# Expert stage with slot experts in a row: a third split buffer pair kept to the end, inner layers ahead of casts, casts on ScalarE, routing put in another order

## The diff under test

- **Casts.** `by_scalar` gives ACT all casts of the expert stage but f1(0) and f2(0). New on ACT are dn(1), f2(2), dn(2), all three of 3, of 4 and of 15: twelve in each stage.
- **Buffer pairs.** `three(i, part)` lets f1 and f2 use the third pair from f2(2) to f2(15); before, it was from f1(2) to f2(14). The down chunks may use it up to dn(15), before up to dn(13).
- **Inner layers.** On ACT the tanh of i's front stands ahead of the cast of f2(i+1), on DVE hidden(i) ahead of the split of f2(i+1). For i = 15 cast and split of dn(15) stand ahead of yC's copies and of hidden(15).
- **Routing.** On PE ranks come ahead of front(1), combine and the first gathers into the middle of u(1), then weights(0), gathers in lots of 6 and 6 instead of 4, 4 and 4. On DVE gate_part(0) and up_part(0) move ahead of the second maximum, X's low half behind it, split dn(0) ahead of gate_part(1). On ACT the second exponential stands ahead of dn(0)'s cast, and the gathered copies come in other lots.

```diff
@@ -389,7 +389,7 @@
         first_of = {q: min(i for i in range(N_EXP) if SEQ[i][0] == "ABC"[q]) for q in range(3)}
-        by_scalar = lambda name, i: not dense(i) or (name, i) in (("f1", 1), ("f2", 1), ("dn", 0), ("f1", 2))
+        by_scalar = lambda name, i: i > 0 or name == "dn"
         split_no = {}
@@ -911,7 +911,7 @@
 
-                three = lambda i: (0, 1, 2) if 2 <= i < N_EXP - 1 else (0, 1)
+                three = lambda i, part: (0, 1, 2) if i > 2 or (i, part) == (2, 1) else (0, 1)
 
@@ -925,12 +925,12 @@
                     if dense(i):
-                        columns(("g", l, i), [(0, HID, ("moe_w_gate_2", l, who, 0, KT))], slots=three(i),
+                        columns(("g", l, i), [(0, HID, ("moe_w_gate_2", l, who, 0, KT))], slots=three(i, 0),
                                 scalar=by_scalar("f1", i), mid=first)
...
                             job()
-                        columns(("u", l, i), [(0, HID, ("moe_w_up_2", l, who, 0, KT))], slots=three(i),
+                        columns(("u", l, i), [(0, HID, ("moe_w_up_2", l, who, 0, KT))], slots=three(i, 1),
                                 scalar=by_scalar("f2", i), mid=second)
@@ -943,7 +943,7 @@
                         w_h, w_l = (a.rearrange("p (k n) -> p k n", k=half) for a in next_split(
-                            eng, parts, (("gu1", l, i), ("gu", l, i))[c], CW, three(i), by_scalar(("f1", "f2")[c], i)))
+                            eng, parts, (("gu1", l, i), ("gu", l, i))[c], CW, three(i, c), by_scalar(("f1", "f2")[c], i)))
                         noted(("f1", "f2")[c], i)
@@ -970,8 +970,9 @@
                     tiles_ = next_split(eng, [(0, None, ("moe_w_down_2", l, whose(i), 0, CT))], end, CW,
-                                        (0, 1) if i >= N_EXP - 2 else (0, 1, 2) if i else (0, 1), by_scalar("dn", i))
+                                        (0, 1, 2) if i else (0, 1), by_scalar("dn", i))
                     noted("dn", i)
+                    assert i < N_EXP - 2 or split_slot[-1] < 2
                     return tuple(a.rearrange("p (k n) -> p k n", k=CT) for a in tiles_)
@@ -1035,13 +1036,17 @@
 
+                def first_gathers():
+
+                    combine()
+                    gathers(0, 4)
+
                 front(0, logits, None, (counts,))
-                front(1, ranks, lambda: gathers(0, 4))
-                combine()
-                gathers(4, 8)
+                ranks()
+                front(1, None, first_gathers)
                 weights(0)
-                gathers(8, 12)
-                down(0, lambda: gathers(12, 16))
+                gathers(4, 10)
+                down(0, lambda: gathers(10, 16))
 
@@ -1606,17 +1611,17 @@
                 high("f2", 1)
-                gate_of(1)
-                high("dn", 0)
                 eng.wait_ge(rt_arg2, nth(ac, rt_arg2))
...
                 eng.wait_ge(rt_exp2, own(rt_exp2))
+                high("dn", 0)
+                gate_of(1)
+                copy_out(("ct", l), comT, S, part=N_EXP)
                 gathered(0, 4)
-                copy_out(("ct", l), comT, S, part=N_EXP)
-                gathered(4, 8)
                 pair_weights(0)
-                gathered(8, 16)
+                gathered(4, 10)
                 high("f1", 2)
+                gathered(10, 16)
                 high("f2", 2)
@@ -1629,12 +1634,14 @@
                 for i in range(2, N_EXP):
-                    high("f2", i + 1)
+                    if i == N_EXP - 1:
+                        high("dn", i)
                     if not dense(i):
...
                         eng.wait_ge(s_tanh, own(s_tanh))
+                    high("f2", i + 1)
                     for q in range(3):
@@ -1644,7 +1651,8 @@
                                 eng.wait_ge(y_high, own(y_high))
-                    high("dn", i)
+                    if i < N_EXP - 1:
+                        high("dn", i)
                     if not dense(i):
@@ -2421,10 +2429,6 @@
                 split("f1", 1)
-                for t in range(T):
-                    eng.wait_ge(xh_ready, nth(ve, xh_ready))
-                tt(XHL[:, 1, :], X[:, :, :].rearrange("p t d -> p (t d)"), XHL[:, 0, :], ALU.subtract).then_inc(xl_ready, 1)
-                split("f2", 1)
                 eng.wait_ge(*filled_at(("rk", l)))
@@ -2435,11 +2439,33 @@
                 ins.then_inc(sel_ready, 1)
+                split("f2", 1)
+
+                def gate_part(i):
+
+                    h = hid[nth_dense[i] % 2]
+                    eng.wait_ge(g_tanh, nth(ve, g_tanh))
+                    eng.wait_ge(*filled_at(("g", l, i)))
+                    stt(h, h, 1.0, banks[items[("g", l, i)][0]][:, :], ALU.add, ALU.mult).then_inc(*empties(("g", l, i)))
+                    eng.wait_ge(*emptied_at(("g", l, i)))
+
+                def up_part(i):
+
+                    h = hid[nth_dense[i] % 2]
+                    eng.wait_ge(*filled_at(("u", l, i)))
+                    tt(h, h, banks[items[("u", l, i)][0]][:, :], ALU.mult).then_inc(*empties(("u", l, i)))
+                    eng.wait_ge(*emptied_at(("u", l, i)))
+
+                gate_part(0)
+                up_part(0)
                 stt(EM, o1, NEG, EM, ALU.mult, ALU.add).then_inc(ve_done, 1)
...
                 eng.wait_ge(rt_arg2, own(rt_arg2))
+                for t in range(T):
+                    eng.wait_ge(xh_ready, nth(ve, xh_ready))
+                tt(XHL[:, 1, :], X[:, :, :].rearrange("p t d -> p (t d)"), XHL[:, 0, :], ALU.subtract).then_inc(xl_ready, 1)
                 eng.wait_ge(rt_exp, nth(ve, rt_exp))
@@ -2520,21 +2531,21 @@
 
-                gate_part(0)
-                up_part(0)
+                split("dn", 0)
                 gate_part(1)
-                split("dn", 0)
                 eng.wait_ge(*emptied_at(("ct", l)))
...
                 for i in range(1, N_EXP):
-                    split("f2", i + 1)
+                    if i == N_EXP - 1:
+                        split("dn", i)
                     if i == 1:
...
                         hidden(i)
+                    split("f2", i + 1)
                     for q in range(3):
```

More of the change, by code:

```diff
@@ L2461, in moe @@
                 eng.wait_ge(combine_ready, own(combine_ready))
-                def gate_part(i):
-                    h = hid[nth_dense[i] % 2]
-                    eng.wait_ge(g_tanh, nth(ve, g_tanh))
-                    eng.wait_ge(*filled_at(("g", l, i)))
-                    stt(h, h, 1.0, banks[items[("g", l, i)][0]][:, :], ALU.add, ALU.mult).then_inc(*empties(("g", l, i)))
-                    eng.wait_ge(*emptied_at(("g", l, i)))
                 def hidden(i):
@@ L2486, in hidden @@
                     weighed(i)
-                def up_part(i):
-                    h = hid[nth_dense[i] % 2]
-                    eng.wait_ge(*filled_at(("u", l, i)))
-                    tt(h, h, banks[items[("u", l, i)][0]][:, :], ALU.mult).then_inc(*empties(("u", l, i)))
-                    eng.wait_ge(*emptied_at(("u", l, i)))
                 def weighed(i):
```

## The computation

```python
def hierarchical_moe(x, w_grp, b_grp, w_rt, b_rt, w_gate, w_up, w_down):
    p_grp = jax.nn.softmax((x @ w_grp + b_grp).astype(jnp.float32), axis=-1)
    g = jnp.argmax(p_grp, axis=-1)
    w_g = jnp.max(p_grp, axis=-1)
    logits_all = jnp.einsum('bsd,gde->bsge', x, w_rt) + b_rt
    logits = jnp.take_along_axis(logits_all, g[..., None, None], axis=2)[..., 0, :]
    top_val, top_idx = lax.top_k(logits, TOPK_IN_GROUP)             # 2 of the group's 4 experts
    w_e = jax.nn.softmax(top_val, axis=-1) * w_g[..., None]
    expert_id = g[..., None] * EXPERTS_PER_GROUP + top_idx
    combine = jnp.sum(jax.nn.one_hot(expert_id, N_EXPERTS) * w_e[..., None], axis=2)
    ...
        h = jax.nn.silu(einsum('sd,edf->sef', xs, w_gate)) * einsum('sd,edf->sef', xs, w_up)
        return einsum('sef,efd->sd', h * cs[..., None], w_down)
```

## Where the time went without the edit

| | us |
|---|---|
| median of 3 runs | 1573.45 (1571.62 to 1573.88) |
| profiled execution | 1572.79 |
| its span | 1571.0 |
| PE busy | 1411.9 (90%) |
| DVE busy | 1193.0 (76%) |
| ACT busy | 483.1 (31%) |
| mean granted clock | 0.955 |

### Profiler output for the unedited kernel

How to read it: one execution, slowest core, us unless ns; L and a number is a source line. 1 busy time by engine, 2 the same in 40 slices (tenths; PEclk the granted TensorE clock), 3 DMA queues, 4 the chain that set the end, 5 groups by cost and what they waited for, 6 DMA issues and landing times.

```text
span 1571.0 us, 23870 instructions
## 1 busy us (share of the span) xinstructions
PE 1411.9 (90%) x9796; PEld 1280.4 (82%) x9796; DVE 1193.0 (76%) x1517; ACT 483.1 (31%) x812; POOL 23.2 (1%) x49
## 2 busy tenths in 40 slices
PE   6899999997899999998999889988779888899885
PEld 5889889997889989998996788876669777797664
DVE  6798799686798899686668876777576688667775
ACT  3422320123222320122016141266210553315641
POOL 0000100000000000001000000000000000000000
PEclk9999999998999999998998999999979998999998
DMA  6434744533434534435440334598635214358870
GB/s 235 140 105 159 254 135 145 178 115 118 156 109 161 198 125 161 161 110 182 135 161 1 108 135 137 189 302 284 213 125 181 98 56 147 117 168 273 286 267 27
DMA packets 205963, 249.72 MB, mean 159 GB/s; under 512 B 5738, under 2 KB 191210, under 8 KB 205856
## 3 DMA queue, kind: packets, MB, share of 16 engines
q1 hardware_dynamic: 199968, 226.61, 43.9%
q0 software_dynamic: 5072, 18.73, 3.3%
q10 hardware_dynamic: 816, 2.87, 0.5%
HBM read 246.09 MB, written 2.10 MB: 158 GB/s over the span
## 4 chain that ended last, share of the span: by engine, by line
PE 57%; DVE 25%; ACT 7%; DMA 6%; issue 3%; SPq 0%; DVEq 0%; ACTq 0%
PE bank L435 37%; DVE wL L1723 8%; DMA ring<-in_moe_w_up 6%; PE bank L1009 4%; PE bank L630 3%; DVE wH L1721 3%; ACT wH L1582 3%; DVE proj L1896 2%; PE bank L953 1%; DVE work L1915 1%; PE bank L748 1%; PE bank L466 1%; DVE work L1950 1%; PE bank L990 1%; PE bank L454 1%
## 5 line engine op out<-in xcount | busy, mean ns | idle before, releaser
L435 PE MATMUL bank<-hH,wH 128*128 128x256 f32 x1648 | 485.7, 295 | 33.7 <-DVE wL L1723 17.6
L435 PE MATMUL bank<-hL,wH 128*128 128x256 f32 x1648 | 474.3, 288 | 0.0
L435 PE MATMUL bank<-hH,wL 128*128 128x256 f32 x1648 | 473.8, 288 | 0.0
L1723 DVE TENSOR_TENSOR wL<-ring,wH 128x2048 fp32r<-128x2048 f32 x184 | 419.8, 2281 | 41.3 <-ACT wH L1582 36.2
L435 PEld LDWEIGHTS bank<-hH,wH 128*128 128x128 f32 x1648 | 324.7, 197 | 44.9 <-DVE wL L1723 37.7
L435 PEld LDWEIGHTS bank<-hL,wH 128*128 128x128 f32 x1648 | 324.9, 197 | 0.7
L435 PEld LDWEIGHTS bank<-hH,wL 128*128 128x128 f32 x1648 | 324.3, 197 | 0.0
L1721 DVE CAST wH<-ring 128x2048 fp32r<-128x2048 f32 x138 | 168.5, 1221 | 40.7 <-PE bank L435 29.7
L435 PE MATMUL bank<-wH,hH 128*128 128x256 f32 (+1 forms) x400 | 114.7, 287 | 3.1 <-DVE hL L2071 3.1
L435 PE MATMUL bank<-wL,hH 128*128 128x256 f32 (+1 forms) x400 | 113.0, 283 | 0.0
L435 PE MATMUL bank<-wH,hL 128*128 128x256 f32 (+1 forms) x400 | 113.0, 283 | 0.0
(11 more groups left out here) (438 smaller groups left out, 2165.0 us busy)
## 6 DMA issues: line engine op xcount, KB each, us to landing
ring<-in_w_gate SPq DMA_DIRECT2D x40, 1024.0 KB, 5.2
ring<-in_w_in SPq DMA_DIRECT2D x34, 1024.0 KB, 5.3
ring<-in_moe_w_down SPq DMA_DIRECT2D x32, 1024.0 KB, 4.9
ring<-in_moe_w_gate SPq DMA_DIRECT2D x40, 512.0 KB, 4.0
ring<-in_moe_w_up SPq DMA_DIRECT2D x40, 512.0 KB, 5.1
ring<-in_moe_w_gate SPq DMA_DIRECT2D x12, 1024.0 KB, 5.4
ring<-in_moe_w_up SPq DMA_DIRECT2D x12, 1024.0 KB, 5.6
ring<-in_sb_w_in SPq DMA_DIRECT2D x12, 1024.0 KB, 5.1
```

Source lines behind the costliest of these rows:

```text
L435: last = mm(ps[:, m * CW:m * CW + (width if token_major else S)], a, b, start=k == 0 and i == 0, stop=k == KT - 1 and i == 2)
L1723: tt(low, raw_w, high, ALU.subtract).then_inc(split_ready, 1)
```

## Forecast, written ahead of the run

PE was taken as the bound (1411.9 of 1571.0 us busy), with time lost in its waits and low-clock stretches. Tail 30 + routing 11 + 0 = 41 us off 1573.45 gave 1532.5 us, range 1522 to 1546.

## Measured

The edit saved 2.7% of the run time.

The changed kernel takes 1528.95 us (median of 4 runs, 1528.41 to 1530.81), the kernel before 1572.96 (1571.62 to 1573.88): a ratio of 0.9727, 95% interval 0.9713 to 0.974, so 44 us less. Forecast were 1532.5 and 41 us. The profiled execution took 1528.41 us, with a span of 1526.6 against 1571.0.

A forecast was written before the change was run, and what follows sets the result against it.

The forecast's parts named there:

- Tail: Experts 14 and 15: three waits and the low clock behind them go, 2 x 15.8 - 1.2 = 30 us, bounds 26 and 32.
- the narrow cover: Expert 15's up product: turned_low(14) is done at 1122.1, 0.4 us before u(15) wants the bank.
- the walk: Forward timing of expert 15's chain with the change: u(15) runs to 1128.3, down(14) to 1131.2, all three waits go.
- The next stage's split: After the first stage, DVE's first split stands ahead of the layer norm: 1.2 of 3.5 us exposed.
- Routing: End of routing: shorter waits at gathers and g(2), less low clock; 5.5 us a stage, 11 in all, bounds 8 and 17.
- The wait at the combine: Routing: weights ready at about 933.0, PE's products done at 930.99, so about 2 us of wait remain at the combine.
- The second wait: Routing: about 1.1 us remain at a gather behind up_part(1), which still stands behind weighed(0).
- Casts on ScalarE: Twelve chunks a stage move from DVE to ACT, each ready 0.70 us later but covered: cost 0, bounds 0 and 16.8.
- Rival 2: The casts moved to ScalarE lie on the path, +16.8 us: 1549 us; chance 0.07.
- Slot experts: Inner layers ahead of casts: the ring keeps the period, waits move from turn to front; worth 0, gain 2 to loss 20.
- rival 3: Slot experts: tanh(i) ahead of the cast makes in-order ACT wait for PE; slower, 1590 us; chance 0.05.
- Sum: Whole kernel: tail 30, routing 11 and 0 for the rest make 41 us, 1532.5 us by the median.

The follow-up runs named there:

- e3: Changed kernel with casts and splits of f2(i+1) ahead of tanh(i) and hidden(i) again, as before the change: 1530.89 us, ratio 0.9725.
- e4: Changed kernel with the 24 casts that it gave to ScalarE back on DVE: 1528.97 us, ratio 0.9716.
- e7: Changed kernel with the first four gathers ahead of combine and X's low half ahead of gate_part(0): 1530.35 us, ratio 0.973.
- e10: Changed kernel with SP reading expert numbers early, plus turned layer's copy and turned_low(i) ahead of dn(i)'s cast and split: 1547.97 us, ratio 0.984.

## Afterwards

### Why the prediction was right, point by point

- **Tail: 30 us forecast, 27.6 measured** (28.4 in the tail less 0.8 behind it). The changed kernel's first stage:

```profile
1103.81 1.92 ACT L1587 ACTIVATE wH<-ring 128x2048 fp32r<-128x2048 f32 x1 [3.20 <-DMA ring<-in_moe_w_gate]
1108.17 0.39 PE L435 MATMUL bank<-hH,wH 128*128 128x256 f32 x1 [1.87 <-DVE wL L1731]
1109.12 1.92 ACT L1587 ACTIVATE wH<-ring 128x2048 fp32r<-128x2048 f32 x1 [0.57 <-DMA ring<-in_moe_w_down]
1113.35 0.42 DVE L2523 TENSOR_TENSOR hsR<-bank,hsR 128x256 fp32r<-128x256 f32 x1
1117.20 2.29 DVE L1731 TENSOR_TENSOR wL<-ring,wH 128x2048 fp32r<-128x2048 f32 x1 [1.36 <-ACT wH L1587]
1122.11 0.69 DVE L1751 TENSOR_TENSOR hidR<-L,hidR 128x512 fp32r<-128x512 f32 x1
1122.95 0.47 PE L1010 MATMUL bank<-wH,hidR 128*128 128x512 f32 x1
```

  dn(14) is cast at 1109.1, which in the old times (9 us later by then) is 1118: forecast were 1117. turned_low(14) ends at 1113.8 and u(15) starts at 1114.3: the narrow cover is 0.5 us, forecast 0.4. dn(15) is ready at 1119.5, 3.5 us ahead of down(15), forecast 3.7. hidR(15) is ready at 1122.8 and down(15) starts at 1122.95 with no wait, forecast 0.3 us apart. Both clocks are 1.00. What the walk missed is the second row: g(15) waits 1.87 us for f1(15) (0.68 in the second stage). The walk let g(15) start as before. f1(15)'s load was issued at the old place in the walk but took 7.4 us instead of 5.5 by the page's DMA part for that stretch, and PE was earlier. Undone inner order (e3) has no such wait and a load of 5.5 us. Why the load was slower was not settled. These two waits, 2.55 us, are about what the tail lacks to 30. They also make the narrow cover look better than it is: they start u(15) later. Where g(15) starts without a wait, u(15) can wait for turned_low(14), 0.72 us in each stage of e4 and 0.47 in the first of e7, though not in e3 (0.7 us ahead). So the cover held here with some luck; the row of e4:

```profile
1115.52 0.36 PE L435 MATMUL bank<-hH,XHL 128*128 128x256 f32 x1 [0.72 <-DVE hsR L2523]
```

- **The next stage's split: 1.2 us forecast, 0.8 measured**, between the last scatter and the second stage.
- **Routing: 11 us forecast; 11.6 measured, 10.0 and 10.2 by the experiments.** The wait at the combine is 2.13 us (forecast 2.0). The second wait is 1.21 us (forecast 1.1), behind up_part as forecast, though it stands at down(0) and not at a gather:

```profile
928.71 0.39 PE L872 MATMUL bank<-early,proj 128*16 128x128 f32 x2 [2.13 <-DVE proj L2486]
939.02 0.47 PE L1010 MATMUL bank<-wH,hidR 128*128 128x512 f32 x1 [1.21 <-DVE L L2456]
946.79 0.28 PE L435 MATMUL bank<-hH,wH 128*128 128x256 f32 x1
```

  g(2) starts at 946.79, 5.4 us earlier than in rows 7 when the 3.5 us ahead of the stage are taken off; in the second stage it is 6.0. The 6.2 us at clock 0.72 behind the combine cost 1.7 us in the first stage, and in the second the clock cost nothing, where I kept 0.6 in each. In sum that is 1.7 against 1.2, from two stages that differ.
- **Casts on ScalarE: 0 forecast, 0 measured** (e4). Rival 2 and the Trainium skill's rule on offloading ("Perfetto Trace Analysis", "Optimizing Scalar/DVE Operations") ask which engine is the faster or the busier. The trace agrees on the speeds (1.92 against 1.22 us), and by e4 neither placing changes the time: in experts 2 to 4 PE has no gap (55.00 of 55.00 us), and dn(15) is ready 3.5 us before PE wants it.
- **Slot experts: 0 forecast, -1.7 measured.** The period stayed at 10.70 us, L967's 13 us went, and L953 with L991 took up 10. The margin of 0.7 us that rival 3 hangs on shows as ACT's idle time between tanh and the next cast: 0.58, 0.63 and 0.66 us in three periods. e10 shows what happens at a place where there is no such margin.
- **Sum: 41 us forecast, 41.7 less 0.8 = 40.9 in the profile's pieces that contain changed work.** That it is so near is in part luck: the tail fell 2.4 us short, and the slot experts gave 1.7 that I had at nothing. The medians differ by 44. The other 3 us were not forecast, and nothing in the steps explains them. With the profile's own 3.5 us ahead of the first stage they fit, but the other kernels' profiles show that piece at 896 and at 901 us whatever was edited, and the medians of the kernel before range from 1572.3 to 1574.0 in the sets of runs; so I leave them open.

### What to carry to other kernels

Walk a pipeline's last item: where a rotation of buffers ends early, the item that follows is held by its predecessor's product, and the low clock behind the waits adds to the price (here 4.2 us to 11.6 in each stage). Reordering pays at waits that end last and is worth nothing in a loop that something else paces; find the pace first (here a ring of loads with 0.74 us of SP in it). Moving work ahead of a cast on an engine that runs in order was free where its input was ready earlier than the cast's (0.6 us here); e10's step of the same kind, whose input ACT had to wait 4.2 us for, cost 25 us.
